# Hybrid decoder layer: order of the loads and of the recurrence's passes around the attention tiles of the input projection

**Profile.** The page is one execution under the profiler, slowest core; times in us unless marked ns, Lnnn a source line. Parts: engine busy times, 40 slices in busy tenths (PEclk is TensorE's granted clock), DMA queues, the critical chain, the costliest instruction groups (busy, mean ns, idle before and its releaser), DMA issues.

```text
span 3144.9 us, 53428 instructions
## 1 busy us (share of the span) xinstructions
PE 3003.2 (95%) x20726; PEld 2420.9 (77%) x20726; DVE 2025.2 (64%) x3817; ACT 822.9 (26%) x1937; POOL 286.9 (9%) x510
## 2 busy tenths in 40 slices
PE   8999999999999889898999999999999999999997
PEld 6888778887765566676788888888888877888776
DVE  4444566656898433227866766766766778787887
ACT  1000144432215433301322222222222233222233
POOL 0000011100000444405000000000000000000000
PEclk9999999999989999999999999999999999999998
DMA  6333000004210687850323323323233245333221
GB/s 171 82 87 86 18 11 9 10 20 118 68 48 8 204 249 248 253 163 17 116 72 127 113 80 128 102 91 125 95 101 125 75 126 168 114 129 103 86 86 71
DMA packets 338063, 322.59 MB, mean 103 GB/s; under 512 B 20601, under 2 KB 323686, under 8 KB 336408
## 3 DMA queue, kind: packets, MB, share of 16 engines
q1 hardware_dynamic: 322996, 277.61, 28.2%
q0 software_dynamic: 14816, 41.57, 4.2%
HBM read 296.37 MB, written 22.74 MB: 101 GB/s over the span
## 4 chain that ended last, share of the span: by engine, by line
PE 84%; DVE 7%; issue 4%; ACT 2%; DMA 1%; POOLq 1%; POOL 0%; DVEq 0%; SPq 0%; ACTq 0%
PE ps L1281 45%; PE ps L804 11%; PE ps L868 7%; PE ps L749 6%; PE ps L1114 4%; PE ps L1253 4%; PE ps L1074 1%; PE ps L1102 1%; POOLq L442 1%; PE ps L1210 1%; DMA W<-in_cache_k_dram 1%; DVE BIG L2246 1%; PE ps L1093 0%; ACT XT L1783 0%; DVE XT L3187 0%
## 5 line engine op out<-in xcount | busy, mean ns | idle before, releaser
L1281 PE MATMUL ps<-BIG,UA 128*128 128x272 f32 x2288 | 539.0, 392 | 0.6 <-ACT UV L1834 0.4
L1281 PEld LDWEIGHTS ps<-BIG,UA 128*128 128x128 f32 x2288 | 434.6, 190 | 90.8 <-issue 1.4
L1281 PE MATMUL ps<-XT,UA 128*128 128x272 f32 x1400 | 331.6, 392 | 0.0
L1281 PEld LDWEIGHTS ps<-XT,UA 128*128 128x128 f32 x1400 | 266.0, 190 | 54.8
L1281 PE MATMUL ps<-BIG,DA 128*128 128x272 f32 x1200 | 294.2, 394 | 9.5 <-ACT UV L1935 3.2
L1281 PEld LDWEIGHTS ps<-BIG,DA 128*128 128x128 f32 x1200 | 227.1, 190 | 60.1 <-issue 12.1
L749 PE MATMUL ps<-XT,W 128*128 128x272 f32 (+1 forms) x832 | 194.5, 395 | 1.7 <-ACT XT L1546 0.9
L749 PEld LDWEIGHTS ps<-XT,W 128*128 128x128 f32 (+1 forms) x832 | 153.9, 185 | 43.8 <-issue 5.8
L868 PE MATMUL ps<-BIG 64*64 64x64 f32 (+1 forms) x3072 | 144.6, 231 | 21.2 <-DVE BIG L2246 12.7
L868 PEld LDWEIGHTS ps<-BIG 64*64 64x64 f32 x3072 | 126.2, 135 | 35.5 <-DVE BIG L2246 19.7
L1281 PE MATMUL ps<-BIG 128*128 128x272 f32 x432 | 108.8, 393 | 1.8 <-issue 1.7
(11 more groups left out here) (631 smaller groups left out, 5443.9 us busy)
## 6 DMA issues: line engine op xcount, KB each, us to landing
BIG<-in_w_up_dram SPq DMA_DIRECT2D x176, 512.0 KB, 5.9
W<-in_w_in_dram SPq DMA_DIRECT2D x38, 1024.0 KB, 5.7
BIG<-in_w_down_dram SPq DMA_DIRECT2D x96, 384.0 KB, 3.8
W<-in_cache_k_dram SPq DMA_DIRECT2D x128, 128.0 KB, 3.4
W<-in_cache_k_dram POOLq DMA_DIRECT2D x128, 128.0 KB, 3.7
W<-in_cache_v_dram SPq DMA_DIRECT2D x128, 128.0 KB, 3.5
W<-in_cache_v_dram POOLq DMA_DIRECT2D x128, 128.0 KB, 3.5
h_keep<-H SPq DMA_DIRECT2D x22, 544.0 KB, 2.7
```

The source lines that it names most:

```text
L1281: last = nc.tensor.matmul(ps[:, bank, 0:HALF], weights[:, k], x[:, k], start=start and k == 0, stop=k == kc - 1, skip_group_check=not start)
```

**Starting point.**

- median of 3 runs: 3150.02 us (3147.59 to 3152.22)
- profiled execution, its own time: 3146.54 us
- span of its records: 3144.9 us
- TensorE matmul busy: 3003.2 us, 95%
- VectorE busy: 2025.2 us, 64%
- ScalarE busy: 822.9 us, 26%
- chain that ended last, by engine: PE 84%, DVE 7%, issue 4%, ACT 2%
- HBM traffic: 101 GB/s over the span

**Computes.**

```python
proj = x @ w_in                                   # 2048 -> 4896 columns; the attention part is 1536 of them
q = rope_partial(proj[..., :K_OFF]...); k = rope_partial(proj[..., K_OFF:V_OFF]...)
att = attend(q, k, v)
...
def step(S, inp):                                 # one token of the recurrence
    r_t, w_t, k_t, v_t, kk_t, a_t = inp
    sa = jnp.einsum('bhij,bhj->bhi', S, -kk_t)
    S = (S * w_t[:, :, None, :] + sa[..., :, None] * (kk_t * a_t)[..., None, :]
         + v_t[..., :, None] * k_t[..., None, :])
    return S, jnp.einsum('bhij,bhj->bhi', S, r_t)
...
mix = jnp.concatenate([att, rw], axis=-1) @ w_out
x1 = layer_norm(DN_ALPHA * x + mix, ln1_g, ln1_b)
ffn, conv_new = conv_ffn(x1, conv0, w_up, conv_w, conv_b, w_down)
y = layer_norm(DN_ALPHA * x1 + ffn, ln2_g, ln2_b)
```

**Patch.** The vectors' loads are issued before the second attention tile's weights instead of after them. GpSimd issues the second half of the states only once VectorE has done the first pass, and VectorE's first half no longer waits for the second half. The passes are dealt out by a table (before and after the norms of each tile) instead of always 2 and 3. The table deals 63 passes to the tiles, where the loop before dealt 60.

```diff
@@ SyncE
             sp.wait_ge(S["pair_pool"], PAIRS + 1)
             sp.wait_ge(S["ld_ready"], PAIRS + 1)
-            load_in(ATT_ORDER[1], 1, 7)
             sp.wait_ge(S["sv_out"], 16 * PAIRS + 16)
             for b in range(DEC_BATCH):
                 sp.dma_start(SV_ROWS[b * 16:b * 16 + 16], dec_vecs[...]).then_inc(S["sv_in"], 16)
-            for t in range(2, ATT_TILES):
+            for t in range(1, ATT_TILES):
                 load_in(ATT_ORDER[t], t % 3, 7 + t // 3)
@@ VectorE
                 for half in range(2):
-                    dve.wait_ge(S["state_in"], 32)
+                    dve.wait_ge(S["state_in"], 16 * half + 16)
+                    if half == 0:
+                        first_step[0] = linked[0] + 1
...
+            RECUR = [(2, 4)] + [(2, 3), (2, 4)] * 4 + [(2, 3), (2, 3), (2, 1)]
             for t in range(ATT_TILES):
-                recur(2)
+                recur(RECUR[t][0])
...
-                recur(3)
+                recur(RECUR[t][1])
@@ GpSimd
-            for half in range(2):
-                pool.dma_start(SD[half], st_v[:, 32 * half:32 * half + 32]).then_inc(S["state_in"], 16)
+            pool.dma_start(SD[0], st_v[:, 0:32]).then_inc(S["state_in"], 16)
+            pool.wait_ge(S["dve_chain"], first_step[0])
+            pool.dma_start(SD[1], st_v[:, 32:64]).then_inc(S["state_in"], 16)
```

More of the change, by code:

```diff
@@ L213, in hybrid_layer_kernel @@
         n_stored = [0]
+        first_step = [0]
         STEPS = {"solve_dve": ["p2", "p3", "b0", "b1", "b2", "b3", "g"], "solve_pe": ["s3", "n4", "p3", "m", "m2", "m4", "b3", "g"],
```

**Estimate beforehand.** TensorE was taken to bound the stage, waiting for VectorE only at the twelve tiles' end. Sum: 3150.0 - 3.2 - 1.0 + 0.2 gives 3146.0 us, 8 times in 10 between 3141.5 and 3150.5.

**After the run.** The kernel needs nearly the same time, 0.13% less.

In 20 runs each the changed kernel took 3145.24 us (median, 3140.84 to 3149.48) and the kernel before 3149.78 us (3143.78 to 3154.85). The ratio is 0.9987, 95% interval 0.9981 to 0.9993: about 4.1 us faster, between 2 and 6. (The ratio is not simply that of the two medians, which differ by 4.5 us.)

The account below looks back on a forecast made before the run.

Parts of the forecast that it names:

- The main cause: Last tile: one pass instead of three between its rotation and the final one, maximum 4.6 us earlier, TensorE gains its 3.2 us wait.
- TensorE's wait for the ninth rotation would stay: End of the twelve tiles: the 4.6 us wait stays, since five passes still stand between the two rotations before it.
- the clock would fall in it: In the wait for the ninth rotation the clock should still drop to half (0.50), as before until about 944 us.
- the second tile's weights would come in time: Weights land near 727 us, used at 732; landing some 4 us late was the strongest way to a slower kernel.
- nothing of the gain comes from passes taken from beside the prompt's heads: Prompt's heads pace themselves between TensorE and ScalarE, so fewer passes beside them bring nothing.
- The step on the clock: Behind the tiles: without the second gap the clock may come back sooner, a further 1 us or so.
- a fixed length: If the low clock stretch has a fixed length, half of the 3.2 us is lost again.
- The price of the late rotation: VectorE reaches the eleventh tile about level, at worst 1 us late; 0.2 us in the sum for a late rotation.
- The step on the loads: Vectors and first half, 1.8 MB, take 7 to 8 us, so two passes fit ahead of the first tile's norm.

**Why the prediction was right, and where steps of it were not.**

The time was right: 3146.0 us was forecast (3141.5 to 3150.5), 3145.24 us measured, a ratio of 0.9987. That range also holds a kernel that gained nothing, so the mechanism has to be judged by the traces. The main cause is the one that the prediction named. VectorE had three passes of the recurrence, 2.29 us each, between the last two rotary products that it finishes (the ninth and the tenth, called rotations here), and TensorE waited 3.2 us for the maximum of the first head's scores, which VectorE makes behind them; with one pass there the wait is gone. With three passes put back ahead of the final rotation and all else left as changed, the kernel took 3151.95 us (ratio to before 1.0009, 1.0 to 1.0018), and the wait was 3.08 us again. (The prediction put that wait one product behind the one for the ninth rotation; there are 6.7 us of products between them.) The prediction was also right that TensorE's wait for the ninth rotation would stay, that the clock would fall in it, that the second tile's weights would come in time (the twelve tiles took 206.6 us from first to last product in both kernels, and TensorE waited for none of their weights), and that nothing of the gain comes from passes taken from beside the prompt's heads: from the first head's product of probabilities and values to the first page transpose behind the heads it took 96.9 us before and 96.8 us with the change.

The step on the clock failed. The prediction counted 1 us more because the clock might come back sooner once the second gap was closed. By the trace the products did become shorter, by 1.4 us, but not by the clock: between the second head's scores and the first product of probabilities and values, both kernels took 3.1 us, and the clock rose at the same point of the work. The half-clock stretch was shorter, 13.6 us instead of 17.1, but the same products lay in it; nor did it have a fixed length, which the prediction had held possible. All 1.4 us lie in the scores of the first two heads, which took twice 4.63 us with the wait between them and 7.87 us without it, at half clock both times. Both heads use half of TensorE's rows each (one the rows 0 to 63, the other 64 to 127), and without the wait the second head's first product, at 936.21 us, starts while the small products of the first are still under way: VectorE got the first head's third block only at 937.21 us. It is not what any two groups of products in a row do: the scores and the groups ahead of and behind them share only 0.07 us. The Trainium skill, "TensorE: Matmul & The Clock Gate", Part 3: Packing small matmuls — row/col tiling, says that matmuls in different row groups of the array run at the same time; this trace agrees, with 7.87 us against 9.26. So the term had nearly the right size for a wrong reason.

The price of the late rotation was set too low. The prediction put it at 1 us at worst and 0.2 us in the sum; TensorE's wait for the ninth rotation grew from 4.6 to 5.7 us, 1.1 us. It laid four added passes, 9.2 us, against all of VectorE's waits for the norm's root, 11.5 us. The table adds five (in tiles one, three, five, seven and nine), and what counts is where they stand. VectorE still waits for TensorE's side at the sixth norm's root, 1.3 us, so up to there nothing is late. Behind that root stand two added passes, 4.6 us, and VectorE's waits there were only 3.6 us in the kernel before (0.31, 1.41, 0.61 and 1.30). Its waits from the sixth norm's root to the copies of the keys, before (that root's own 1.4 us included) and with the change:

```profile
DVE WORK L2300 <- ACT SVT L1672: 3.4, 3, 1.4
DVE RT L2289 <- PE ps L1032: 1.6, 2, 1.3
...
DVE WORK L2302 <- ACT SVT L1672: 1.3, 1, 1.3
```

So VectorE came out 1.0 us late: its copies of the keys behind the eleventh tile started 11.4 us ahead of the end of TensorE's last tile product, where they had started 12.4 us ahead of it, and the five passes between those copies and the ninth rotation carried this 1.0 us on. The sum as it came out is +1.15 - 3.21 - 1.40 = -3.5 us, against -3.2 - 1.0 + 0.2 = -4.0 in the prediction; the two errors cancelled in part, which is luck.

The step on the loads was true but idle. The prediction let the vectors land 7 to 8 us after their issue, at the 258 GB/s of the stretch before; they took 10.2 us from the first issue, VectorE waited 11.1 us instead of 16.5, and the stretch moved 186 GB/s. The prediction took this earlier start for what makes room for the added passes. With the loads moved and the passes dealt as before, the kernel took 3148.32 us, ratio 1.0001 (0.999 to 1.0011): VectorE ran into waits for TensorE at once, 4.1 us for the first norm's product and 3.5 us for the first rotation's. With the new deal and the old loads it took 3145.83 us, ratio 0.999 (0.9981 to 0.9999). The deal alone carries the gain, since VectorE had 11.5 us of waits for the norm's root to fill. With the old loads as with the new ones it still waited 1.3 us at the sixth norm's root and started the copies of the keys 11.4 us ahead of the end of the last tile product, so the earlier start had been used up by then. Whether the loads add a part of the last microsecond in some other way, the intervals don't tell. The one difference that the trace shows there, a clock that rose later with the old loads and cost 1.1 us, comes from a single execution.

The gap that the prediction let stand was the larger prize. With two passes instead of five between the eleventh tile's copies and the twelfth's rotation, and all else as changed, the kernel took 3141.02 us, ratio 0.9978 (0.9969 to 0.9987): the waits fell from 4.56 and 3.21 us to 1.93 and 1.77, and the products behind them from 14.4 to 10.8 us, as the last rotation's and the first head's ran at full clock (1.16 and 2.42 us instead of 2.15 and 4.63).

What stays open: a profiled total can't be laid against another here. From the first page transposes of the sampled tokens' attention to the first product of the output projection, the six profiled executions took 316.1, 321.8, 319.0, 317.1, 316.8 and 322.2 us (before, the change, the loads alone, the deal alone, three passes put back, fewer passes ahead of both rotations). That follows neither the time nor the head at which the recurrence ended. Most of the differences lie in TensorE's waits for key pages of the cache in it, in the same order 20.2, 24.9, 21.7, 20.9, 21.8 and 25.1 us. The changed kernel and the one with fewer passes have the longest, and their profiled executions were the slowest of all their runs, so one execution of each does not tell whether this belongs to the kernel or to the run.

**What to carry to other kernels.**

When background work is dealt out between steps of a pipeline, count what stands between the last steps, where TensorE has nothing left to cover it: there two passes of 2.29 us put back cost 4.7 us between the tiles and the first head's product of probabilities and values, while five passes added in the tiles ahead cost 1.1 us. Count the idle time that they are to fill from the last place where the engine still waits, not over the whole stage. An earlier start of such work is worth nothing while the engine then waits for the same producer; put more work in with it, or see first whether the old idle time already holds it. And price a gap of TensorE with what follows it: here a gap of 4.6 us was followed by a stretch of about 17 us at half clock, with a second gap of 3.2 us in it.

**What the runs showed of the hardware.**

TensorE stayed at the lower of its two levels (granted clock 0.50, 1.2 GHz) for long although it worked: with the change it had no gap from 930.88 us on and was back at full clock only near 943.3 us. The half-clock stretch was 17.1 us before, 13.6 us with the change and 6.8 us with the shortest gaps (from the share of each two-microsecond window at 0.50). The Trainium skill, "TensorE: Matmul & The Clock Gate", Part 1, What's actually happening, gives these two levels; the windows agree, all values between 0.50 and 1.00 being of windows in which the level changed.

In all five kernels with a gap of 4.6 to 5.7 us at that place the clock was down at the gap's end or within half a microsecond of it; in the kernel with 1.93 us at that place it stayed at 1.00 for six more microseconds, and fell behind a further gap of 1.77 us.

The scores of two heads, whose products use different halves of the rows, overlapped by 1.4 us in a pair of 9.3 us, where other groups that follow each other share 0.07 us. A wait between them took that away.
